# Stick-breaking scores as three one-pass products, with the slab splits moved inside each head

**Trace summary.** How to read it: one execution, slowest core, us unless ns; L and a number is a source line. 1 busy time by engine, 2 the same in 40 slices (tenths; PEclk the granted TensorE clock), 3 DMA queues, 4 the chain that set the end, 5 groups by cost and what they waited for, 6 DMA issues and landing times.

```text
span 1310.5 us, 16447 instructions
## 1 busy us (share of the span) xinstructions
PE 1297.0 (99%) x6464; PEld 1055.5 (81%) x6464; DVE 766.7 (59%) x1184; ACT 690.2 (53%) x1070; POOL 194.7 (15%) x260
## 2 busy tenths in 40 slices
PE   8999999999999999999999999999999999999998
PEld 7787777787778887888888888788888888888886
DVE  4696443435544545595775958822157778786553
ACT  5547555357676334554635546544335667675332
POOL 0002332151000000000000000003712333431000
PEclk9999999999999999999999999999999999999999
DMA  8333221464111234143070430372612122231311
GB/s 311 90 107 119 81 81 65 111 189 120 65 41 56 97 97 165 60 142 115 1 250 8 150 107 1 97 229 81 142 35 79 60 96 73 67 104 52 118 65 65
DMA packets 64444, 130.72 MB, mean 100 GB/s; under 512 B 3999, under 2 KB 33695, under 8 KB 60272
## 3 DMA queue, kind: packets, MB, share of 16 engines
q1 hardware_dynamic: 58320, 110.81, 25.1%
q0 software_dynamic: 5904, 18.81, 5.9%
q10 hardware_dynamic: 144, 0.06, 0.0%
HBM read 126.77 MB, written 2.88 MB: 99 GB/s over the span
## 4 chain that ended last, share of the span: by engine, by line
PE 94%; DMA 2%; DVE 1%; issue 1%; ACT 0%; POOL 0%; SPq 0%; DVEq 0%; POOLq 0%
PE ps_g L728 39%; PE ps_g L751 16%; PE ps_z L751 7%; PE ps_t L1500 7%; PE ps_z L1500 5%; PE ps_z L1611 3%; PE ps_z L1649 3%; PE ps_t L1683 3%; PE ps_z L1428 1%; PE ps_t L1414 1%; PE ps_t L1374 1%; PE ps_t L1533 1%; DMA x_sb<-in_x 1%; PE ps_z L1454 1%; DMA w_raw<-in_w_in_t 1%
## 5 line engine op out<-in xcount | busy, mean ns | idle before, releaser
L728 PE MATMUL ps_g<-act_hi,w_hi 128*128 128x512 f32 x760 | 299.1, 394 | 1.3 <-DVE act_lo L862 0.9
L728 PE MATMUL ps_g<-act_hi,w_lo 128*128 128x512 f32 x760 | 296.0, 390 | 0.0
L728 PE MATMUL ps_g<-act_lo,w_hi 128*128 128x512 f32 x760 | 295.8, 389 | 0.0
L696 DVE TENSOR_TENSOR w_lo<-w_raw,w_hi 128x2048 fp32r<-128x2048 f32 x80 | 182.6, 2283 | 192.9 <-ACT w_hi L688 192.5
L688 ACT ACTIVATE w_hi<-w_raw 128x2048 fp32r<-128x2048 f32 x80 | 152.3, 1904 | 88.1 <-PE ps_g L751 47.9
L728 PEld LDWEIGHTS ps_g<-act_hi,w_hi 128*128 128x128 f32 x760 | 142.7, 188 | 32.6 <-issue 4.1
L728 PEld LDWEIGHTS ps_g<-act_hi,w_lo 128*128 128x128 f32 x760 | 142.7, 188 | 30.1
L728 PEld LDWEIGHTS ps_g<-act_lo,w_hi 128*128 128x128 f32 x760 | 142.8, 188 | 28.5
L751 PE MATMUL ps_g<-w_hi,act_hi 128*128 128x512 f32 x264 | 107.0, 405 | 0.7 <-DVE act_lo L860 0.7
L751 PE MATMUL ps_g<-w_hi,act_lo 128*128 128x512 f32 x264 | 103.2, 391 | 0.0
L751 PE MATMUL ps_g<-w_lo,act_hi 128*128 128x512 f32 x264 | 102.7, 389 | 0.0
(11 more groups left out here) (389 smaller groups left out, 2486.9 us busy)
## 6 DMA issues: line engine op xcount, KB each, us to landing
w_raw<-in_w_in_t SPq DMA_DIRECT2D x30, 1024.0 KB, 4.9
w_raw<-in_nsa_w_in SPq DMA_DIRECT2D x20, 1024.0 KB, 5.1
w_raw<-in_w_up SPq DMA_DIRECT2D x16, 1024.0 KB, 5.5
down_raw<-in_w_down SPq DMA_DIRECT2D x16, 1024.0 KB, 5.3
tile_t<-bias_rev_dram POOLq DMA_DIRECT2D x32, 256.0 KB, 3.1
bc<-stat_rows_dram POOLq DMA_DIRECT2D x24, 256.0 KB, 6.3
w_raw<-in_w_out SPq DMA_DIRECT2D x4, 1024.0 KB, 5.1
w_raw<-in_nsa_w_out SPq DMA_DIRECT2D x4, 1024.0 KB, 5.0
```

The costliest lines, as they stand in the source:

```text
L696: nc.vector.tensor_tensor(slab_view(lo, n), slab_view(raw(n), n), slab_view(hi, n).bitcast(F32), ALU.subtract).then_inc(lo_done, 1)
L728: mm = nc.tensor.matmul(o, stationary, moving, start=(k == 0 and j == 0), stop=(k == KT - 1 and j == 2))
```

**Old kernel.**

- median of 3 runs: 1310.84 us (1310.53 to 1311.0)
- the profiled execution's own time: 1312.24 us
- its span in the trace: 1310.5 us
- PE busy: 1297.0 us, 99%
- DVE, ACT, POOL busy: 766.7, 690.2, 194.7 us
- stick-breaking stage: about 277 to 424 us, 18.02 us a head

**Computes.**

```python
def stick_breaking(q, k, v):
    # q, k: per-head RMS-normed float32; scale = HD_B ** -0.5
    z = jnp.einsum('bqhd,bshd->bhqs', q[:, t0:t1], k[:, :t1]) * scale
    log_keep = jnp.where(strict, jax.nn.log_sigmoid(-z), 0.0)
    suffix = lax.cumsum(log_keep, axis=3, reverse=True) - log_keep
    A = jnp.where(strict, jnp.exp(jax.nn.log_sigmoid(z) + suffix), 0.0)
    out = jnp.einsum('bhqs,bshd->bqhd', A, v[:, :t1])
```

**Modification.** The scores z are no longer one fp32 product but three fp32r products of high and low parts. `qk_hi(h)` on ACT copies q and k of head h to `q_b_hi` and `k_b_hi`, one buffer each for all heads, so it waits until the scores of the head before are done (`b_z`). `qk_lo(h)` on DVE writes q minus its high part, and k minus its high part, over `q_b` and `k_b` in place. Both are made for head h + 1 inside head h: ACT's behind the Tanh of tile 0, DVE's behind the minimum. Those of head 0 stand ahead of the loop. PE waits for `b_qk_lo` in place of `b_normed`. In every head the `split_hi(n+1)` stands behind the softplus high parts now, and the `split_lo(n+1)` behind the minimum and `qk_lo`.

```diff
@@ buffers @@
+        q_b_lo = sb("q_b_lo", [P, HB, S], F32R, at=arena + 3 * K16)
+        k_b_lo = sb("k_b_lo", [P, HB, S], F32R, at=arena + 4 * K16)
+        q_b_hi = sb("q_b_hi", [P, S], F32R, at=tile_t_at)
+        k_b_hi = sb("k_b_hi", [P, S], F32R, at=tile_t_at + 2048)
@@ PE, head h @@
-                pe.wait_ge(b_normed, 2 * h + 2)
+                pe.wait_ge(b_qk_lo, 2 * h + 2)
                 for b in (0, 1, 3, 2):
                     at, w = CAUSAL_AT[b], CAUSAL_W[b]
-                    mm = nc.tensor.matmul(ps_z[:, at:at + w], k_b[:, h, b * P:(b + 1) * P],
-                                          q_b[:, h, b * P:S], start=(b != 3), stop=True,
-                                          skip_group_check=True)
+                    keys, queries = slice(b * P, (b + 1) * P), slice(b * P, S)
+                    for j, (k, q) in enumerate(((k_b_hi[:, keys], q_b_hi[:, queries]),
+                                                (k_b_hi[:, keys], q_b_lo[:, h, queries]),
+                                                (k_b_lo[:, h, keys], q_b_hi[:, queries]))):
+                        mm = nc.tensor.matmul(ps_z[:, at:at + w], k, q, start=(b != 3 and j == 0), stop=(j == 2),
+                                              skip_group_check=True)
@@ ACT @@
+            def qk_hi(h):
+                act.wait_ge(b_normed, 2 * h + 2)
+                if h:
+                    act.wait_ge(b_z, h)
+                for src, dst in ((q_b, q_b_hi), (k_b, k_b_hi)):
+                    nc.scalar.copy(dst[:], src[:, h, :]).then_inc(b_qk_hi, 1)
+
+            qk_hi(0)
             for h in range(HB):
                 n = N_OA + h
-                if h:
-                    split_hi(act, n + 1)
                 act.wait_ge(b_z, h + 1)
...
                     nc.scalar.copy(sp_hi[:, part], sp_t[:, part]).then_inc(b_hi, 1)
-                if h == 0:
-                    split_hi(act, n + 1)
+                split_hi(act, n + 1)
                 act_evacuate(act, n, 0)
+                if h + 1 < HB:
+                    qk_hi(h + 1)
                 act.wait_ge(b_min, h + 1)
@@ DVE @@
+            def qk_lo(h):
+                for e, (src, dst, hi) in enumerate(((q_b, q_b_lo, q_b_hi), (k_b, k_b_lo, k_b_hi))):
+                    dve.wait_ge(b_qk_hi, 2 * h + e + 1)
+                    nc.vector.tensor_tensor(dst[:, h, :], src[:, h, :], hi[:].bitcast(F32), ALU.subtract)\
+                        .then_inc(b_qk_lo, 1)
+
+            qk_lo(0)
             for h in range(HB):
                 n = N_OA + h
-                if h:
-                    split_lo(dve, n + 1)
                 dve.wait_ge(b_ln, h + 1)
...
-                if h == 0:
-                    split_lo(dve, n + 1)
                 dve_evacuate(dve, order, n, 0)
                 dve.wait_ge(b_sfx, h + 1)
...
                 ins.then_inc(b_min, 1)
+                if h + 1 < HB:
+                    qk_lo(h + 1)
+                split_lo(dve, n + 1)
                 dve_evacuate(dve, order, n, 1)
```

More of the change, by code:

```diff
@@ L418, in program @@
         b_sp = sem("b_sp")
+        b_qk_hi = sem("b_qk_hi")
+        b_qk_lo = sem("b_qk_lo")
         b_masked = sem("b_masked")
```

**Forecast.** PE was taken to bound the stick-breaking stage. Wait 4.5, scores -2.2, handovers 0.3 and restart 0.2 make 2.8 us more; on the median companion's 1310.84 that is 1313.6, stated as 1313.7, range 1311.9 to 1316.8.

**Outcome.** The edit hardly moved the run time (+0.32%).

| | median | lowest to highest | runs |
|---|---|---|---|
| before | 1311.24 us | 1310.53 to 1312.37 | 8 |
| changed | 1315.20 us | 1314.57 to 1316.64 | 8 |

The changed kernel takes 1.0032 times as long, 95% interval 1.0024 to 1.0041: 4.0 us more. The profiled execution of it took 1314.57 us, with a span of 1312.8.

What follows compares the result with a forecast made beforehand.

Steps and rivals of the forecast that it cites:

- The likeliest case: Whole kernel: 2.8 us more, 1313.7 us, own range 1312.6 to 1314.6, with no clock fall; chance 0.50.
- the first rival: Clock falls in the new wait at head 0, losing 2.0 us: 1315.7, up to 1317; chance 0.33.
- Head 0's copies are on the path: Ahead of the loop, head 0's copies and remainders make PE wait 4.5 us before the first scores, bounds 4.1 to 4.9.
- The scores take 1.89 us: Three fp32r products replace 2.16 us of fp32 scores per head, saving 0.27, or 2.2 us over eight heads.
- the restart: PE rebuilding its overlaps after the wait at head 0: 0.2 us added.
- 0.18 for narrow products: In each head's scores, excess over the 1.71 us by columns, put on three 128-column matmuls at 0.06 us each.
- the prediction's second rival: In the scores, narrow products cost only their columns: 1.71 us a head, 3.6 saved, 1311.9 us; chance 0.1.
- The handovers inside the heads: Between heads, exp and k's remainder end about when PE comes: 0.1 us each in heads 4 to 6, bounds 0 to 2.1.
- The splits, the slabs, SP's queue cost nothing: Inside the heads, moved splits have 2.2 us of room before the projections, and later buffer release costs SP's queue nothing.
- The clock: In head 0's wait, the clock may fall to 1.2 GHz; 4 us at half pace lose 2.0; chance 0.33.
- The sum: Whole kernel: 4.5 - 2.2 + 0.3 = 2.6 us more, plus 0.2 for PE's restart: 2.8.

Runs made afterwards that it cites:

- e1_early: Changed kernel with head 0's high-part copies moved ahead of ACT's split of slab N_OA and its remainders ahead of DVE's: 1308.85 us, 0.9981 of before.
- e7: Kernel of e1_early with one more 512-column copy on ACT between the next head's copies and exp, heads 0 to 6: 1309.24 us, 0.9984 of before.
- e8: Kernel of e1_early with two more 512-column copies on ACT between the next head's copies and exp, heads 0 to 6: 1312.72 us, 1.0009 of before.
- e4: Kernel before with only the splits moved, split_hi behind softplus and split_lo behind the minimum: 1311.35 us, 0.9998 of before.
- e5: Kernel of e1_early with split_hi and split_lo back in their old places, ahead of Abs and DVE's softplus: 1309.02 us, 0.9985 of before.
- e3_fill: Changed kernel with 18 zero products of 128 columns on PE ahead of the wait for head 0's parts: 1313.86 us, 1.0020 of before.
- e2_before_table: Changed kernel with qk_hi(0) moved only ahead of the small Exp and its table load: 1312.82 us, 1.0012 of before.
- e6_first_quarter_first: Changed kernel with PE doing the last quarter of slab N_VB + 3 ahead of the first scores: 1312.44 us, 1.0009 of before.

**Why the prediction was right, and where it was off.**

It said 1313.7 us, 1311.9 to 1316.8, slower with 0.63. Measured: 1315.2, slower. The wait that decides the direction was foreseen in place, cause and size. The likeliest case's own range, 1312.6 to 1314.6, misses the measured time, and the stated range holds it because it reached to the first rival, which is what happened.

- *Head 0's copies are on the path*: right, instruction by instruction. The wait is 4.26 us with 0.25 of restart, 4.5 in all; 4.5 and 0.2 had been counted, 4.7. The 4.5 was taken from start to start and so held most of the restart already. e1_early shows that the loss is this, with the clock that fell in it.
- *The scores take 1.89 us*: 1.90 to 1.94 in the dense heads. Per head the gain is 0.26 against 0.27, so of the 2.2 forecast for eight heads 1.8 comes in the seven behind the wait; the 0.25 of head 0 is eaten by the restart. The prediction's 0.18 for narrow products was right as a sum and not in its place: in the rows below, 0.11 of it is at the three of 128 columns and 0.07 at the three of 256. By the Trainium skill's 2.5 ns a matmul ("TensorE: Matmul & The Clock Gate", "Wait — 56ns, not 53.3ns?") they would have taken 1.63, an estimate (with it the prediction's second rival comes to 1311.3; its 1311.9 is worked out with 1.71). The trace disagrees: 0.23 us between 512-column products, and behind one of 128 columns 0.06 once, as that page has it, but 0.11 twice:

```profile
336.42 0.22 PE L1438 MATMUL ps_z<-q_b_hi,k_b_hi 128*128 128x128 f32 x1
336.48 0.27 PE L1438 MATMUL ps_z<-q_b_lo,k_b_hi 128*128 128x128 f32 x1
336.59 0.27 PE L1438 MATMUL ps_z<-q_b_hi,k_b_lo 128*128 128x128 f32 x1
336.70 0.33 PE L1438 MATMUL ps_z<-q_b_hi,k_b_hi 128*128 128x256 f32 x1
336.88 0.27 PE L1438 MATMUL ps_z<-q_b_lo,k_b_hi 128*128 128x256 f32 x1
336.99 0.28 PE L1438 MATMUL ps_z<-q_b_hi,k_b_lo 128*128 128x256 f32 x1
337.11 2.10 PE L1420 MATMUL ps_t<-attn_b,v_b 128*128 128x512 f32 x6
```

- *The handovers inside the heads*: 0.3 us in sum had been set aside for heads 4 to 6; the scores behind them take 1.93 or 1.94 in place of 1.90 or 1.91, 0.1 in sum. The edge is there (e7, e8).
- *The splits, the slabs, SP's queue cost nothing*: right (e4, e5); no wait for a slab appears.
- *The clock*: here the choice failed. It was the first rival, with 0.33, and the likeliest case left it out; the granted clock did fall, in the trace and, by the mean clock of 0.998 or 0.997, in all eight executions. Its price had been put at 2.0 and was 1.3 to 1.5: the low stretch lasted 3.4 us (279.8 to 283.2), not 4. That 4 came from the first products of the kernel, whose low level was read from their pace alone; the granted clock of that stretch reads 1.00 in the trace. e3_fill bears the pace out: the same zero products, 36 matmuls in 4.18 us, are 0.12 us apart at a clock of 1.00, where they are 0.21 apart at the start.
- *The sum*: in the traces it is 4.26 - 1.80 = 2.5 without the clock and 1.5 for it. The forecast had 2.8 without the clock and nothing for it, so 0.3 counted too much, in the restart and at the handovers, made up for a part of the missing 1.5. That part is luck. The step that was wrong was to take one row, a fall after 4.3 us, as a coin's toss for a wait of 4.3 to 4.5. The other nine traces, which were not there to be read then, have the fall 2.0 to 4.3 us behind the last matmul, never later, and six of the eleven executions of e2_before_table show it with a wait of 2.6. At 4.3 it was by far the likelier case.

**What to carry to other kernels.**

When work is made "one step ahead" in a loop, look at the step ahead of the first: its place in the queues is a different one, and here a table load, an evacuation and two copies in ACT's order cost 6.3 us with the clock, where the change gained 2.3. Moving one call up in each queue, to where the engines were idle for 8.5 and 5.8 us, turned 4.0 us of loss into 2.3 of gain (e1_early, the lowest median here; e5_old_splits and e7_one_copy_more lie within 0.4 us of it).

When PE, dense until then, gets one wait of several microseconds, count its clock as well: add the low stretch at half pace, and ask whether other work can stand in the gap. One row of a fall tells that it can happen, not when: look for more such places, in other traces too, before giving it a chance.

**What was not expected of the hardware.**

The granted clock's fall doesn't come after one fixed idle time. Every trace has such a place, the idle end behind the kernel's last matmul, and the distance from that matmul's end to the fall, worked out as for rows 10 and 11, is:

| kernel | us | kernel | us |
|---|---|---|---|
| before | 4.3 | e4_splits | 2.9 |
| changed | 3.2 | e5_old_splits | 4.3 |
| e1_early | 2.4 | e6_first_quarter_first | 2.0 |
| e2_before_table | 4.1 | e7_one_copy_more | 3.9 |
| e3_fill | 4.1 | e8_two_copies_more | 2.8 |

The shortest is in e6_first_quarter_first (the last matmul ends at 1306.29, and 0.65 over the microsecond from 1308 puts the fall at 1308.3):

```profile
1305.90 0.39 PE L757 MATMUL ps_z<-w_hi,act_lo 128*128 128x512 f32 x1
...
1308.00:1309.00 1.00, 0.00 (x0) 0.00 (x0) 1.00 (x2) 0.00 (x0) 0.00 (x0) 0.65 0.54 217
```

It fits the three waits in the stage: with 1.46 us the mean clock shows no fall in any of 11 executions, with 2.6 in 6 of 11, with 4.3 in 8 of 8. What decides between the early and the late falls is not shown.

Matmuls of zeros, 36 in 4.18 us, kept the clock at 1.00 (e3_fill) where it fell in the same wait left idle. The 0.25 us that PE loses on restarting is about the same after a wait of 0.16 us (first scores 2.17, e3_fill), of 0.3 (2.18, e8_two_copies_more) and of 2.6 (2.14, e2_before_table), against 1.92 in a dense row.
